# Sigmoid and Silu written with Tanh, inverse roots by Newton steps on VectorE, and a gate-value product on GpSimd in a hybrid encoder layer

**Profile.** How to read it: one execution, slowest core, us unless ns; L and a number is a source line. 1 busy time by engine, 2 the same in 40 slices (tenths; PEclk the granted TensorE clock), 3 DMA queues, 4 the chain that set the end, 5 groups by cost and what they waited for, 6 DMA issues and landing times.

```text
span 2691.1 us, 27100 instructions; the slowest of 8 cores (2673.4 to 2691.1 us)
## 1 busy us (share of the span) xinstructions
PE 1949.6 (72%) x9056; PEld 814.6 (30%) x9056; DVE 1454.0 (54%) x1347; ACT 1357.5 (50%) x1578; POOL 280.7 (10%) x468
## 2 busy tenths in 40 slices
PE   4732378888567888879957323888875688888897
PEld 2410132222233333334434101222222233333343
DVE  2568744343464777742335687434344656777423
ACT  4668578888133333321155795787872333333211
POOL 1101210000401111110011112000013011111000
PEclk9875699999798999989978656999997899999899
DMA  6400000000247333363343000000003563333332
GB/s 163 81 0 4 20 1 8 8 1 1 73 155 94 34 34 32 32 100 113 110 138 68 2 12 10 1 16 1 1 1 92 154 79 33 35 36 32 82 110 102
DMA packets 128567, 139.11 MB, mean 52 GB/s; under 512 B 95792, under 2 KB 96304, under 8 KB 128304
## 3 DMA queue, kind: packets, MB, share of 16 engines
q0 software_dynamic: 103616, 47.07, 14.6%
q1 hardware_dynamic: 24816, 90.31, 10.6%
HBM read 148.76 MB, written 33.55 MB: 68 GB/s over the span
## 4 chain that ended last, share of the span: by engine, by line
PE 36%; ACT 24%; DVE 18%; issue 12%; DMA 6%; POOL 2%; SPq 0%; ACTq 0%; DVEq 0%; POOLq 0%
PE ps L426 34%; ACT sb L394 22%; DVE sb L408 14%; DMA sb<-out 3%; POOL sb L397 2%; PE ps L429 2%; DVE sb L397 2%; ACT L394 1%; DMA sb<-x 1%; ACT sb L412 1%; DVE sb L436 1%; DMA sb<-w_up 1%; DMA sb<-w_down 1%; DVE sb L432 1%; SPq L374 0%
## 5 line engine op out<-in xcount | busy, mean ns | idle before, releaser
L426 PE MATMUL ps<-sb 128*128 128x512 bf16 (+3 forms) x8160 | 1878.0, 381 | 508.2 <-ACT sb L394 275.9
L426 PEld LDWEIGHTS ps<-sb 128*128 128x128 bf16 (+1 forms) x8160 | 752.7, 99 | 1606.7 <-issue 894.2
L394 ACT ACTIVATE sb<-sb 128x1024 f32<-128x1024 f32 (+9 forms) x424 | 373.9, 891 | 720.8 <-DVE sb L408 373.5
L408 DVE SCALAR_TENSOR_TENSOR sb<-ps,sb 128x2047 f32<-128x2047 f32 (+1 forms) x304 | 506.5, 1674 | 238.9 <-ACT sb L394 219.5
L394 ACT ACTIVATE sb<-ps 128x1024 bf16<-128x1024 f32 (+1 forms) x544 | 516.7, 996 | 124.3 <-PE ps L426 123.9
L423 DVE RECIPROCAL sb<-ps 64x1024 f32<-64x1024 f32 x32 | 209.9, 6559 | 384.8 <-PE ps L426 384.8
L394 ACT ACTIVATE sb<-ps,sb 128x2048 f32<-128x2048 f32 (+1 forms) x152 | 246.3, 1655 | 168.6 <-PE ps L426 168.4
L397 POOL TENSOR_TENSOR sb<-sb 128x512 bf16<-128x512 bf16 (+4 forms) x272 | 157.1, 601 | 1225.0 <-PE ps L426 696.7
L408 DVE SCALAR_TENSOR_TENSOR sb<-sb 128x1024 bf16<-128x1024 f32 (+3 forms) x224 | 256.3, 1176 | 11.8 <-DVE sb L423 0.9
L429 PE MATMUL ps<-sb 128*128 128x128 bf16 (+1 forms) x896 | 80.8, 244 | 219.2 <-DVE sb L408 108.1
L397 DVE TENSOR_TENSOR sb<-ps,sb 128x128 f32<-128x128 f32 (+2 forms) x256 | 127.7, 551 | 203.9 <-DMA sb<-out 126.8
(11 more groups left out here) (18 smaller groups left out, 149.7 us busy)
## 6 DMA issues: line engine op xcount, KB each, us to landing
sb<-x SPq DMA_DIRECT2D x64, 512.0 KB, 5.3
out<-sb SPq DMA_DIRECT2D x64, 512.0 KB, 3.3
sb<-w_up POOLq DMA_DIRECT2D x88, 256.0 KB, 4.4
sb<-out SPq DMA_DIRECT2D x32, 512.0 KB, 4.3
sb<-w_down POOLq DMA_DIRECT2D x44, 256.0 KB, 10.1
sb<-w_in POOLq DMA_DIRECT2D x16, 360.0 KB, 18.7
sb<-w_o POOLq DMA_DIRECT2D x16, 256.0 KB, 22.0
sb<-cst SPq DMA_DIRECT2D x6, 512.0 KB, 4.5
```

What stands on the lines that cost most here:

```text
L394: P.add("act", lambda e: e.activation(out=o, in_=i, func=func, **kw), reads=rd, writes=wr)
L408: P.add("dve", lambda e: e.scalar_tensor_tensor(out=o, in0=a, scalar=s, in1=b, op0=op0, op1=op1), reads=rd, writes=[o])
L426: P.add("pe", lambda e: e.matmul(o, l, r, start=start, stop=stop), reads=[l, r], writes=[o])
```

**Old kernel.**

| quantity | value |
|---|---|
| time, median of 3 runs (range) | 2696.42 us (2693.64 to 2696.48) |
| profiled execution, span of the slowest core | 2691.1 us |
| spans of the 8 cores | 2673.4 to 2691.1 us |
| busy: TensorE, VectorE, ScalarE, GpSimd | 72%, 54%, 50%, 10% |
| chain that ended last: TensorE, ScalarE, VectorE, issue | 36%, 24%, 18%, 12% |
| ScalarE table loads | 58, mean 1283 ns |
| TensorE in 900 to 1000 us (up projection) | 88.62 us busy, granted clock 1.00 |

**Reference program.**

```python
def rms_norm(x, g):
    y = x * lax.rsqrt(jnp.mean(x * x, axis=-1, keepdims=True) + EPS)
    return y * g

# mixer (x + this)
proj = rms_norm(x, ln_mix_g) @ w_in               # 512 + 512 + 256 + 128 + 32 columns
xc = depthwise_conv(lru_x, lru_conv_w, lru_conv_b, 2)
h_sum = rg_lru(xc, ..., reverse=False) + rg_lru(xc, ..., reverse=True)
y_lru = jax.nn.gelu(lru_g) * h_sum
c_q = rms_norm(q_lat, q_norm_g)
c_kv = rms_norm(kv_lat, kv_norm_g)
y_mla = dense_attention_blocked(q_full, k_full, v)
y = concat([rms_norm(y_lru, g1), rms_norm(y_mla, g2)]) @ w_o

# feed-forward (h + this), then a last rms_norm
u = rms_norm(h, ln_ffn_g) @ w_up                  # 2 x 2816 columns
u = depthwise_conv(u, ffn_conv_w, ffn_conv_b, 1)  # 3 taps
g, val = u[..., :2816], u[..., 2816:]
out = (jax.nn.silu(g) * val) @ w_down
```

**Modification.** Sigmoid in the gelu becomes `0.5 * (1 + tanh(z / 2))`, with the half moved into a constant (`ggh`). Silu becomes the same form: ScalarE makes `tanh(g / 2)`, GpSimd multiplies the gate by the value, and VectorE joins the two in one operation; the half goes into the value's convolution weights and bias. Every normalization's inverse root, before Sqrt on ScalarE and a reciprocal on VectorE, becomes an integer guess and three Newton steps on VectorE.

```diff
+        def rsqrt_newton(o, v, tmp):
+            ts("dve", o.bitcast(I32), v.bitcast(I32), -0.5, 1597463007.0, ALU.mult, ALU.add)
+            for _ in range(3):
+                stt(tmp, o, -0.5, o, ALU.mult, ALU.mult)
+                tt("dve", tmp, tmp, v, ALU.mult)
+                stt(o, tmp, 1.5, o, ALU.add, ALU.mult)
+
         def rstd_from_ss(o, ss, tmp, inv_n):
-            ts("dve", tmp, ss, inv_n, EPS, ALU.mult, ALU.add)
-            act(tmp, tmp, AF.Sqrt)
-            recip(o, tmp)
+            w = int(o.shape[1])
+            v = nwt[:, 0:w]
+            ts("dve", v, ss, inv_n, EPS, ALU.mult, ALU.add)
+            rsqrt_newton(o, v, tmp)
...
+        ts("dve", ggh, CST[:, C_GGRP:C_GGRP + 4], 0.5, None, ALU.mult)
+        ts("dve", CST[:, C_FW + 66:C_FW + 132], CST[:, C_FW + 66:C_FW + 132], 0.5, None, ALU.mult)
+        ts("dve", CST[:, C_FB + 22:C_FB + 44], CST[:, C_FB + 22:C_FB + 44], 0.5, None, ALU.mult)
...
-                        act(g1, g0, AF.Sigmoid, scale=GC2)
-                        tt("dve", gg[:, oc - 4, j * 512:(j + 1) * 512], g1, pf, ALU.mult)
+                        act(g1, g0, AF.Tanh, scale=0.5 * GC2)
+                        stt(gg[:, oc - 4, j * 512:(j + 1) * 512], g1, 1.0, pf, ALU.add, ALU.mult)
...
-                act(TM[:, 0:8], TM[:, 0:8], AF.Sqrt)
-                recip(RSQ[:, 0:8], TM[:, 0:8])
+                rsqrt_newton(RSQ[:, 0:8], TM[:, 0:8], nwt2[:, 0:8])
...
-            act(gst, gst, AF.Sqrt)
-            recip(grs, gst)
+            rsqrt_newton(grs, gst, nwt2)
...
                     if part == 0:
-                        act(sgl, accg, AF.Silu)
-                tt("dve", actT[:, j, :], sgl, accv, ALU.mult)
+                        act(sgl, accg, AF.Tanh, scale=0.5)
+                tt("pool", accv, accg, accv, ALU.mult)
+                stt(actT[:, j, :], sgl, 1.0, accv, ALU.add, ALU.mult)
```

More of the change, by code:

```diff
@@ L8 @@
 BF16 = mybir.dt.bfloat16
+I32 = mybir.dt.int32
 ALU = mybir.AluOpType
@@ L51 @@
 NCST = _o
-_DTSIZE = {F32: 4, BF16: 2}
+_DTSIZE = {F32: 4, BF16: 2, I32: 4}
 def _prod(xs):
@@ L455, in build_program @@
         ig2 = alloc("ig2", BF16, [8])
+        nwt = alloc("nwt", F32, [32])
+        nwt2 = alloc("nwt2", F32, [32])
+        ggh = alloc("ggh", F32, [4])
         dma(CST, cst_d[:, 0:NCST_SB])
@@ L709, in build_program @@
                 tt("dve", h0, h0, h1b, ALU.add)
-                stt(yTl[:, c, :], h0, CST[:, C_GGRP + c:C_GGRP + c + 1], gg[:, c, :], ALU.mult, ALU.mult)
+                stt(yTl[:, c, :], h0, ggh[:, c:c + 1], gg[:, c, :], ALU.mult, ALU.mult)
             for nm in ("xc0", "xc1", "xcb0", "xcb1", "ra0", "a20", "iu0", "ra1", "a21", "iu1", "ra2", "a22", "iu2", "ra3", "a23", "iu3", "h0", "h1b", "gg", "gate_b"):
```

**Predicted.** A loop through VectorE and ScalarE, not TensorE, was taken to set the up projection's step. 2696 + 219 (up) + 61 (output) + 4 (down) + 5 (input projection) gives 2985 us, range 2940 to 3035 us.

**After the run.** New time over old: 1.132, so slower.

The changed kernel takes 3050.8 us (median of 4 runs, 3046.89 to 3061.51) against 2696.45 us: ratio 1.132, 95% interval 1.130 to 1.134. It is 354 us slower; the forecast was 2985 us with a range up to 3035 us, so the direction was right and the size too small by 66 us.

The account below looks back on a forecast made before the run.

Parts of the forecast that it names:

- the product would stand in the loop of the up projection's step: Up projection: next gate Identity and VectorE's last product wait for GpSimd's multiply; 5.0 us more a step, +219 us over 44.
- Tanh would cost what Silu did: Up projection, ScalarE: Tanh should cost the same as Silu, so no time added.
- The output projection's +61 us: Output projection: inverse root lies in the loop between blocks; 1.9 us more a block, +61 us over 32 blocks.
- roughly balanced, up to +10 us: Input projection: about two table loads of 1.28 us a tile go, two roots grow by 1.9 and 0.5 us.
- The step that failed: Down projection: the longer root hides behind TensorE, apart from the last block of each sequence; about +4 us.
- The risk named on the high side: Up projection: TensorE's longer gaps could lower its granted clock and make it the limit there; no size given.
- The strongest way to the other side: GpSimd's product slides beside other work, removed loads win back the roots: 2690 us; chances faster 0.02, within 0.2% 0.01.

**Why the prediction was wrong in size.**

The main cause of the 354 us is GpSimd's product inside the up projection's step. It made the step 20.69 us instead of 16.03 us and the stage 202 us longer over both sequences; with Silu and VectorE's product put back alone the kernel took 2827.18 us, 224 us less. It is a wait and not work: with the product kept on GpSimd, but with two gate and tanh buffers, VectorE's last product one step later and a third weight buffer, the kernel took 2804.58 us and the up projection 335.7 us a sequence, against 455 us in the changed kernel and 354 us before. That stage was forecast well. What made the forecast too small is the down projection, +80.5 us where +4 us was expected.

- The forecast that the product would stand in the loop of the up projection's step, with ScalarE's gate Identity and VectorE's last product waiting for it, was right. It had +5.0 us a step and +219 us; measured were +4.66 us and +202 us, as the product took 4.50 us rather than 4.7 us and the handovers 0.16 us rather than 0.3 us.
- That Tanh would cost what Silu did was right: 1.91 us both.
- The output projection's +61 us, for a root in the loop from block to block, was right: +58.7 us, from a block of 8.57 us instead of 6.48 us. That the sizes agree so well is in part luck: the root grew by 2.1 us a block and not by 1.9 us, but from the last store to the up projection's first tap the changed kernel took 17.9 us instead of 19.7 us (core 4, first sequence).
- The input projection was forecast as roughly balanced, up to +10 us, and was: +1.3 us. Of the 24 ScalarE table loads that went (58 to 34), 18 were in this stage (24 to 6). With the roots alone put back on ScalarE these loads came back too, and the stage took 188.1 and 168.1 us a sequence instead of 190.0 and 169.9 us.
- The step that failed: "In the down projection the same lengthening hides behind TensorE, apart from the last block of each sequence, about +4 us." The stage became 80.5 us longer. TensorE was nearly always busy there, but it did not set the block: the load of the next residual was ordered behind the block's store, and this loop took 9.72 us a block already before, against the 9.5 us that TensorE's matmuls take. So there was no room to hide in for a root that grew by 2.1 us, and the loop became 11.79 us; TensorE ran ahead and ended the first sequence's last block some 43 us before the stage's end. With Sqrt and reciprocal put back alone the kernel took 2923.6 us, and the down projection fell by 31 us a sequence. With Newton kept and only the residual loaded one block ahead, the kernel took 2975.95 us and a block 9.5 us; so the loop, not VectorE's work, held it.
- A term that was missing: GpSimd's queue also holds the orders of the down projection's weights, now behind the last product. TensorE waited 16.48 us for the first of them instead of 3.62 us (core 0, first sequence). The down projection keeps 9.5 and 8.0 us a sequence when the roots alone are undone, and gives back 8.5 and 5.5 us when the product alone is.
- The risk named on the high side, a lower granted clock making TensorE the limit of the up projection, was not what happened. The granted clock did fall to 0.86 over 1000 to 1200 us of the changed kernel (core 0), but the product's wait set the step all the same: from 1000 to 1062 us of core 4 the chain that ended last holds no TensorE work. Nor did TensorE's wait for late weights set it: with a third weight buffer alone 87 of its 88 us went, and the kernel still took 3048.94 us.

The strongest way to the other side, GpSimd's product sliding beside other work, is real, but it needs the second buffers, the later last product and the third weight buffer, which the change did not have; and with them the longer roots still kept the kernel at 2804.58 us, over the 2690 us named for that case.

**What to carry to other kernels.**

A stage in which one engine is nearly always busy can hold a second loop of the same length or a longer one, since the busy engine may be running ahead of it; before calling an addition hidden, add that loop up, with store, next load and landing on one queue in it, and compare it with the busy engine's time. Work moved to an idle engine costs its whole duration if the next step waits for a buffer that it reads, so give it a second buffer and take its result one step later, and ask what else that engine's queue orders: here weights stood behind the product. When one wait is taken away and little comes back, look for a second one of nearly equal length before giving up the theory.

**What the runs showed of the hardware.**

Two engines on one memory hardly disturbed each other here: where second buffers and a third weight buffer let GpSimd's product run beside VectorE's taps (the multiply-and-add operations of the convolution), the product took 4.53 us instead of 4.50 us and two taps 4.80 us as ever. The Trainium skill's page SBUF — State Buffer, "Who interferes with whom", says that a VectorE instruction with at most one SBUF input, outside its two-port modes, does not contend with GpSimd; the taps read one operand from PSUM and one from SBUF, and the trace agrees. VectorE's last product, which has two SBUF inputs, never ran beside GpSimd's product in that kernel, so it shows nothing for that case.

A chain of dependent operations on single columns is dear on VectorE: each was about 0.16 us long, but the eleven of an inverse root took 2.9 us from the first one's start to the start of the scaling that uses it, 0.27 us apiece, while the old way through ScalarE and back took 0.82 us.

TensorE's granted clock fell when it stood still. In the changed kernel with a third weight buffer alone it stood for 4.70 us. The rows are windows of core 4: start and end, length, then busy us of TensorE, its weight loads, VectorE, ScalarE and GpSimd, then granted clock, DMA share, GB/s.

```profile
1006.60:1011.30 4.70, 0.01 (x1) 0.02 (x1) 4.46 (x2) 0.00 (x0) 0.87 (x1) 0.93 0.49 46
1011.30:1013.00 1.70, 1.69 (x5) 0.66 (x6) 0.00 (x0) 1.69 (x1) 0.00 (x0) 0.50 1.41 136
1013.00:1015.00 2.00, 2.00 (x8) 0.80 (x7) 0.00 (x0) 2.00 (x2) 0.00 (x0) 0.73 0.07 11
1015.00:1017.00 2.00, 2.00 (x11) 0.91 (x10) 1.73 (x1) 0.17 (x1) 0.00 (x0) 1.00 0.00 0
```

It came back at half clock (the 1.2 GHz level) and was at full clock (2.4 GHz) again from 1015 us. Its 32 gate matmuls took 8.41 us instead of the 7.07 us of the value's 32, which cost nothing here, since the value's matmuls had to wait for VectorE anyway. In the kernel before, with gaps of 1.85 us in the up projection, the granted clock from 900 to 1000 us was 1.00.
